# Attention of a hybrid decoder layer: two score slots of three PSUM banks with one exp of 1536 columns each, and the causal mask written into P by GpSimd

## The edit

A slot becomes three banks, taken from the run of all 544 banks of the 16 heads, so that a slot can hold the end of one head and the start of the next: 182 slots, the last of them with one bank. PSUM holds two slots instead of three, one exp covers 1536 columns, and there are four P tiles instead of five. The mask matmuls and their constant go; after the exp GpSimd writes zeros above the diagonal of the diagonal blocks in P, two blocks in one instruction where they fit, and the PV matmuls of that slot wait for it. The PV blocks of a chunk that begins in a slot in which another chunk ends are put off to the next turn, as before, and the exp that reuses that P tile now waits for that later turn. The transposes of q and k come in eighths, four to a turn. Scaling w_out moves from GpSimd to VectorE, into the turns of heads 11 and 12, and two tiles of w_up are fetched early in the attention.

```diff
-    NPT = 5
-    pt = [sb(B3.take(2048), 1024, BF16) for _ in range(NPT - 1)]
-    pt.append(sb(t2_o + 3 * 4096, 1024, BF16))
+    NPT = 4
+    pt = [sb(B3.take(3072), 1536, BF16) for _ in range(2)]
+    pt += [sb(t2_o + 8192 + 3072 * q_, 1536, BF16) for q_ in range(2)]
...
-    SLOTS = 17
-    NSL = 16 * SLOTS
+    BANKS = [(hg, parts) for hg in range(16) for parts in HEAD_BANKS]
+    SB = 3
+    NSL = -(-len(BANKS) // SB)
     LOOK = 3
...
+    last_turn = []
     for n in range(NSL):
+        ends = sorted(k_ for k_ in chunk_end if chunk_end[k_] == n)
+        last_turn.append(n)
+        for (hg, c, j, o_) in jobs(n):
+            later = bool(ends) and (hg, c) > ends[0]
+            PVJ[n + 1 if later else n].append((n, o_, hg, c, j))
+            if later:
+                last_turn[n] = n + 1
...
     for hg in range(15):
-        for grp in range(4):
-            TJ[SLOTS * hg + (3, 5, 8, 13)[grp]] = (hg + 1, grp)
+        t0 = -(-HB * hg // SB)
+        for q_ in range(8):
+            TJ[t0 + q_ + q_ // 4] = (hg + 1, q_ // 2, q_ % 2)
...
+    WOUT_AT = {HB * h_ // SB + q_: p_ for p_, (h_, q_) in enumerate(itertools.product((11, 12), (0, 5, 7, 10)))}
...
 def pool_program(e):
-        for p_ in range(8):
-            e.wait_ge(wout_in[p_ % 2], 16 * (p_ // 2 + 1))
...
-            e.tensor_tensor(out=woutb[:, p_, :], in0=stage[p_ % 2], in1=gtb[:, 0:1024], op=ALU.mult).then_inc(wout_sb, 1)
+        for n in range(NSL):
...
+            if DIAG[n]:
+                e.wait_ge(p_sb, n + 1)
+            for (a_, b_) in DIAG[n]:
+                if b_ is None:
+                    select(pt[n % NPT][:, a_:a_ + 128], ALU.is_ge, 0.0, 1, -1).then_inc(msk_sb, 1)
+                else:
+                    two = pt[n % NPT][:, a_:2 * b_ - a_].rearrange("p (b c) -> p b c", b=2)[:, :, 0:128]
+                    e.affine_select(out=two, in_=two, pattern=[[0, 2], [1, 128]], compare_op=ALU.is_ge, fill=0.0, base=0,
+                                    channel_multiplier=-1).then_inc(msk_sb, 1)
...
 def pe_program(e):
-                if n >= 3:
-                    e.wait_ge(p_sb, n - 2)
+                if n >= 2:
+                    e.wait_ge(p_sb, n - 1)
...
-                        if diag:
-                            last = mm(bank[:, o_:o_ + 128], ident_b, tribias_b, False, True)
...
                 e.wait_ge(p_sb, m + 1)
-                for (m_, o_, c, j) in PVJ[m]:
+                if DIAG[m]:
+                    e.wait_ge(msk_sb, MASKED[m])
+                for (m_, o_, hg, c, j) in PVJ[m]:
...
 def act_program(e):
             if n >= NPT:
-                e.wait_ge(pv_ps, n - NPT + 2)
-            e.activation(out=pt[n % NPT], in_=psum[:, (n % 3) * 1024:(n % 3) * 1024 + 1024], func=AF.Exp).then_inc(p_sb, 1)
+                e.wait_ge(pv_ps, last_turn[n - NPT] + 1)
+            w_ = 512 * len(BANKS[SB * n:SB * n + SB])
+            e.activation(out=pt[n % NPT][:, 0:w_], in_=psum[:, (n % 2) * 1536:(n % 2) * 1536 + w_], func=AF.Exp).then_inc(p_sb, 1)
...
 def dve_program(e):
+            if n in WOUT_AT:
+                p_ = WOUT_AT[n]
+                e.wait_ge(wout_in[p_ % 2], 16 * (p_ // 2 + 1))
...
+                tt(woutb[:, p_, :], stage[p_ % 2], gtb[:, 0:1024], ALU.mult).then_inc(wout_sb, 1)
```

More of the change, by code:

```diff
@@ L1 @@
+import itertools
 import numpy as np
@@ L85, in build_program @@
     ones_b = sb(CA.take(256), 128, BF16)
-    tribias_b = sb(CA.take(256), 128, BF16)
     modfm = sb(CA.take(192), 48, F32)
@@ L156, in build_program @@
     kt = [sb(B3.take(4096), 2048, BF16) for _ in range(2)]
-    NPT = 5
-    pt = [sb(B3.take(2048), 1024, BF16) for _ in range(NPT - 1)]
-    pt.append(sb(t2_o + 3 * 4096, 1024, BF16))
+    NPT = 4
+    OT_O_ = (LIMIT - 8 * T * 2) // 64 * 64
+    pt = [sb(B3.take(3072), 1536, BF16) for _ in range(2)]
+    pt += [sb(t2_o + 8192 + 3072 * q_, 1536, BF16) for q_ in range(2)]
+    assert t2_o + 8192 + 2 * 3072 <= OT_O_
     oN = [sb(B3.take(4096), 2048, BF16).rearrange("p (i d) -> p i d", i=NT) for _ in range(2)]
@@ L252, in build_program, with jobs @@
                   + full(2, 9) + [[(2, 9), (2, 11)], [(2, 10), (3, 14)]] + full(3, 13) + [[(3, 13), (3, 15)]])
-    assert len(HEAD_BANKS) == 34
-    SLOTS = 17
-    NSL = 16 * SLOTS
+    HB = len(HEAD_BANKS)
+    assert HB == 34
+    BANKS = [(hg, parts) for hg in range(16) for parts in HEAD_BANKS]
+    SB = 3
+    NSL = -(-len(BANKS) // SB)
     LOOK = 3
+    last_slot = [(HB * (hg + 1) - 1) // SB for hg in range(16)]
     chunk_end = {}
-    for b_, parts in enumerate(HEAD_BANKS):
+    for b_, (hg_, parts) in enumerate(BANKS):
         for (c_, j_) in parts:
-            chunk_end[c_] = b_ // 2
+            chunk_end[(hg_, c_)] = b_ // SB
+    def jobs(n):
+        for b_, (hg, parts) in enumerate(BANKS[SB * n:SB * n + SB]):
+            o_ = b_ * 512
+            for (c, j) in parts:
+                yield hg, c, j, o_
+                o_ += min(512, 512 * (c + 1) - 128 * j)
     PVJ = [[] for _ in range(NSL + 1)]
+    last_turn = []
     for n in range(NSL):
[L266 to L273, removed]
+        ends = sorted(k_ for k_ in chunk_end if chunk_end[k_] == n)
[5 more added lines that the diff above has]
+                last_turn[n] = n + 1
     assert not PVJ[NSL]
@@ L277, in build_program @@
         for job in PVJ[n]:
-            first_job.setdefault((n // SLOTS, job[2]), job)
+            first_job.setdefault(job[2:4], job)
     TJ = {}
     for hg in range(15):
-        for grp in range(4):
-            TJ[SLOTS * hg + (3, 5, 8, 13)[grp]] = (hg + 1, grp)
+        t0 = -(-HB * hg // SB)
+        for q_ in range(8):
+            TJ[t0 + q_ + q_ // 4] = (hg + 1, q_ // 2, q_ % 2)
     TURNS = max(TJ) + 1
-    t_before = {n: sum(1 for n_ in TJ if n_ < n) + 4 for n in TJ}
+    DIAG = []
+    for n in range(NSL):
+        offs = [o_ for (hg, c, j, o_) in jobs(n) if j >= 4 * c]
+        DIAG.append([])
+        while offs:
+            a_ = offs.pop(0)
+            b_ = offs[0] if offs and 2 * offs[0] - a_ <= 512 * SB else None
+            if b_ is not None:
+                offs.pop(0)
+            DIAG[n].append((a_, b_))
+    MASKED = list(itertools.accumulate(len(d) for d in DIAG))
+    WOUT_AT = {HB * h_ // SB + q_: p_ for p_, (h_, q_) in enumerate(itertools.product((11, 12), (0, 5, 7, 10)))}
     def span(c, j):
@@ L296, in closed @@
     def closed(n):
-        hg, s_ = n // SLOTS, n % SLOTS
-        return [(hg, c) for c in range(4) if chunk_end[c] == s_]
+        return sorted(k_ for k_ in chunk_end if chunk_end[k_] == n)
     GM = [list(range(sum(GSZ[:g]), sum(GSZ[:g + 1]))) for g in range(len(GSZ))]
@@ L365, in build_program @@
     qk_ps, qk_sb = S("qk_ps"), S("qk_sb")
-    s_ps, p_sb, pv_ps = S("s_ps"), S("p_sb"), S("pv_ps")
+    s_ps, p_sb, msk_sb, pv_ps = S("s_ps"), S("p_sb"), S("msk_sb"), S("pv_ps")
     den_sb, o_sb = S("den_sb"), S("o_sb")
@@ L429, in pool_program @@
         e.memset(tri_f, 1.0).then_inc(k_pool, 1)
-        e.memset(res1, 0.0).then_inc(k_pool, 1)
         e.wait_ge(k_pool, 1)
@@ L434, in pool_program @@
         select(tri_f, ALU.is_ge, 0.0, 1, -1).then_inc(k_pool, 1)
[L435 to L438, removed]
+        e.wait_ge(k_pool, 4)
         e.tensor_copy(out=ident_b, in_=ident_f).then_inc(k_pool, 1)
@@ L547, in pool_program @@
                         gain(n - 3)
-        for p_ in range(8):
-            e.wait_ge(wout_in[p_ % 2], 16 * (p_ // 2 + 1))
-            if p_ == 0:
-                e.wait_ge(pv_ps, 8 * SLOTS)
-                e.wait_ge(mod_sb, 12)
-            e.tensor_tensor(out=woutb[:, p_, :], in0=stage[p_ % 2], in1=gtb[:, 0:1024], op=ALU.mult).then_inc(wout_sb, 1)
-        for m in range(3):
-            e.dma_start(out=wupb[m], in_=wup_v[:, m]).then_inc(wup_in[m], 16)
+        for n in range(NSL):
+            if n == 4:
+                for m in range(2):
+                    e.dma_start(out=wupb[m], in_=wup_v[:, m]).then_inc(wup_in[m], 16)
+            if DIAG[n]:
[7 more added lines that the diff above has]
+                                    channel_multiplier=-1).then_inc(msk_sb, 1)
+        e.wait_ge(pv_ps, NSL)
+        e.dma_start(out=wupb[2], in_=wup_v[:, 2]).then_inc(wup_in[2], 16)
         for uc, (m, half) in enumerate(UNITS):
@@ L584, in ada @@
             return last
-        e.wait_ge(k_pool, 15)
+        e.wait_ge(k_pool, 12)
         e.wait_ge(k_dve, 2)
@@ L674, in pe_program, with qk_transposes @@
                 last.then_inc(gate_ps, 1)
-        def qk_transposes(hg, grp):
+        def qk_transposes(hg, grp, lo, hi):
             QS, KS, VS, W, h = head_cfg(hg)
             src = QS if grp // 2 == 0 else KS
-            if hg == 8 and grp == 0:
+            if hg == 8 and grp == 0 and lo == 0:
                 e.wait_ge(gain_sb, 32)
@@ L685, in qk_transposes @@
                 e.wait_ge(cum_sb, 27)
-            for s_ in range(8):
+            for s_ in range(lo, hi):
                 last = e.transpose(out=pbank_bf(7)[0:W, s_ * 128:(s_ + 1) * 128],
```

(47 more changed lines are left out.)

## The program it belongs to

```python
hn = rms_norm(x, g_mix) * (1 + sc1) + sh1          # sc, sh, gt from silu(c) @ w_ada + b_ada
proj = hn @ w_in                                   # 8 MoBA heads and 8 FoX heads of 64
# MoBA: causal attention; of the 256-key blocks in the past each query keeps its best 3
# FoX: causal attention with a bias cum[q] - cum[k] from a forget gate
s = where(k_pos <= q_pos, s, NEG_INF)
o = softmax(s) @ v
x = x + gt1 * (concat(o) @ w_out)
hn = rms_norm(x, g_ffn) * (1 + sc2) + sh2
u = conv3(hn @ w_up)                               # causal, depthwise
a, val = split(u)
x = x + gt2 * ((silu(a) * val) @ w_down)
```

## Baseline

| what | before |
|---|---|
| time, median of 3 runs | 1144.92 us (1143.83 to 1147.43) |
| time of the profiled execution | 1144.96 us |
| its span on the slowest core | 1143.4 us |
| busy TensorE | 1058.8 us (93%) |
| busy VectorE | 619.9 us (54%) |
| busy ScalarE | 566.3 us (50%) |
| busy GpSimd | 241.6 us (21%) |
| exps of the attention (x272) | 252.3 us busy, 8.9 us idle before them |
| causal mask matmuls | 16 in each of 16 heads |

### Its profile

How to read it: one execution, slowest core, us unless ns; L and a number is a source line. 1 busy time by engine, 2 the same in 40 slices (tenths; PEclk the granted TensorE clock), 3 DMA queues, 4 the chain that set the end, 5 groups by cost and what they waited for, 6 DMA issues and landing times.

```text
span 1143.4 us, 21918 instructions; the slowest of 8 cores (1135.4 to 1143.4 us)
## 1 busy us (share of the span) xinstructions
PE 1058.8 (93%) x7776; PEld 593.1 (52%) x7776; DVE 619.9 (54%) x952; ACT 566.3 (50%) x770; POOL 241.6 (21%) x288
## 2 busy tenths in 40 slices
PE   0998999989869999999979979999999999999998
PEld 0994555443347776676644544444444444444443
DVE  1015743476734333332314436997498747875985
ACT  2006733433359999998965564451044304430430
POOL 1002436543200000033000001432033301430330
PEclk9959999999969999998989999999999999999999
DMA  9904543542201111047550011422034202420315
GB/s 246 288 1 117 143 75 57 94 65 47 38 1 21 20 17 20 17 118 163 138 148 1 1 37 38 111 56 38 1 92 77 49 5 56 92 38 1 74 54 241
DMA packets 34937, 82.76 MB, mean 72 GB/s; under 512 B 19472, under 2 KB 19472, under 8 KB 32400
## 3 DMA queue, kind: packets, MB, share of 16 engines
q1 hardware_dynamic: 29504, 55.13, 16.5%
q0 software_dynamic: 5328, 26.23, 14.3%
HBM read 94.99 MB, written 8.39 MB: 90 GB/s over the span
## 4 chain that ended last, share of the span: by engine, by line
PE 76%; DVE 10%; issue 7%; ACT 3%; DMA 2%; DVEq 1%; SPq 0%; ACTq 0%
PE psum L573 64%; PE psum L738 7%; DVE arena L1154 4%; DVE arena L913 3%; DMA arena<-w_ada 2%; DVE arena L1011 2%; PE psum L687 2%; PE psum L602 2%; PE psum L777 1%; ACT arena L840 1%; ACT arena L889 1%; DVE arena L980 1%; ACT arena L825 1%; DVE arena L1113 0%; PE psum L661 0%
## 5 line engine op out<-in xcount | busy, mean ns | idle before, releaser
L573 PE MATMUL psum<-arena 128*128 128x512 bf16 (+11 forms) x4768 | 947.4, 348 | 51.8 <-DMA arena<-w_ada 27.1
L573 PEld LDWEIGHTS psum<-arena 128*128 128x128 bf16 (+5 forms) x4768 | 439.2, 111 | 455.6 <-issue 81.6
L913 DVE TENSOR_TENSOR arena<-psum,arena 128x1024 f32<-128x1024 f32 (+7 forms) x253 | 174.5, 704 | 182.5 <-PE psum L573 160.6
L872 ACT ACTIVATE arena<-psum 128x1024 bf16<-128x1024 f32 x272 | 252.3, 1081 | 8.9 <-PE psum L573 8.5
L1154 DVE SCALAR_TENSOR_TENSOR arena<-psum,arena 128x1023 f32<-128x1023 f32 (+1 forms) x176 | 224.5, 1279 | 43.8 <-ACT arena L905 33.8
L567 POOL TENSOR_TENSOR arena<-arena 128x1024 bf16<-128x1024 f32 x44 | 107.6, 2446 | 466.0 <-ACT arena L875 256.6
L905 ACT ACTIVATE arena<-psum,arena 128x1024 f32<-128x1024 f32 x88 | 105.7, 1201 | 78.5 <-PE psum L573 60.7
L738 PEld LDWEIGHTS psum<-arena 128*128 128x128 bf16 x2176 | 97.5, 98 | 52.5 <-issue 17.8
L738 PE MATMUL psum<-arena 128*128 128x65 bf16 x2176 | 111.5, 194 | 9.4 <-DVE arena L913 7.3
L904 ACT ACTIVATE arena<-psum 128x2 f32<-128x2 f32 x44 | 7.5, 171 | 190.7 <-PE psum L573 185.5
L1113 DVE RECIPROCAL arena<-psum 128x4 f32<-128x4 f32 x64 | 11.7, 182 | 147.6 <-PE psum L738 147.6
(11 more groups left out here) (85 smaller groups left out, 378.3 us busy)
## 6 DMA issues: line engine op xcount, KB each, us to landing
arena<-x SPq DMA_DIRECT2D x32, 512.0 KB, 15.0
arena<-w_up POOLq DMA_DIRECT2D x22, 512.0 KB, 5.3
arena<-w_down SPq DMA_DIRECT2D x22, 512.0 KB, 3.7
arena<-w_ada SPq DMA_DIRECT2D x4, 2048.0 KB, 31.4
arena<-w_ada POOLq DMA_DIRECT2D x8, 1024.0 KB, 11.3
out<-arena SPq DMA_DIRECT2D x16, 512.0 KB, 2.7
arena<-w_in POOLq DMA_DIRECT2D x6, 1024.0 KB, 14.2
arena<-w_out SPq DMA_DIRECT2D x8, 512.0 KB, 4.5
```

Source lines behind the costliest of these rows:

```text
L573: return e.matmul(out, lhsT=lhsT, rhs=rhs, start=start, stop=stop)
L872: e.activation(out=pt[n % NPT], in_=psum[:, (n % 3) * 1024:(n % 3) * 1024 + 1024], func=AF.Exp).then_inc(p_sb, 1)
L913: return e.tensor_tensor(out=out, in0=in0, in1=in1, op=op)
```

## Expected

ScalarE was taken to set the attention's pace: exps 243 us, stalls 19 and other waits 5 sum to 267 us against 261 before, so 6 us slower: 1151 us, range 1137 to 1164.

## Measured

The kernel now needs 1.9% more time.

The changed kernel takes 1170.32 us (median of 4 runs, 1167.29 to 1171.28), the kernel before 1146.18 us in runs beside it. The ratio is 1.0193, 95% interval [1.0158, 1.0227]: 1.9% slower. The profiled execution took 1170.66 us; its span on the slowest core is 1169.1 us, where before it was 1143.4.

What follows compares the result with a forecast made beforehand.

Steps and rivals of the forecast that it cites:

- The stalls of ScalarE: Attention, slots where a chunk ends: exp n waits for PV of slot n-3, about 53 times at 0.35 us, 19 us.
- TensorE's pieces of such a turn: Turns after a chunk's end: scores 0.65, transposes 0.3, PV 0.4 to 0.65, signalling 0.3, 1.5 to 1.9 us against 1.34.
- The exps: ScalarE in the attention: 181.3 exps of 1536 columns, one every 1.34 us, make 243 us, 9 under 252.
- the price of 512 more columns: Wider exp on ScalarE: 418 ns more, 1201 - 783 for the same function, added to 0.924 us.
- Other waits: ScalarE in the attention: chunk evictions behind w_out on VectorE and the shorter slack, put at 5 us.
- The masks cost nothing: Attention: GpSimd's masks have over a turn to finish, so they cost nothing.

## Afterwards

### Why the prediction was right in its direction and wrong in its size

The forecast was 1151 us, 6 us slower, with a range of 1137 to 1164. The kernel takes 1170, 24 us slower. The main cause is the one that it named, undersized: with two score slots and only four P tiles (the buffers that hold the exps of a slot), the exp that reuses a P tile waits for PV matmuls that TensorE does only after the scores of the exp's own slot. With a fifth P tile added and the attention otherwise unchanged, the kernel took 1152.0 us, 18 us less, and the waits of the exps for PV, 27.2 us in the changed kernel, were gone. The kernel before with four P tiles and its three slots of two banks took 1152.0 us, 0.3% slower than with five: it needs both the two wide slots and the missing tile.

Point by point:

- **The stalls of ScalarE, forecast at 19 us in about 53 turns of 0.35 us: right in kind and number, too short.** There are 52, and they take 27.2 us, 0.52 each. The forecast summed TensorE's pieces of such a turn, scores, transposes, PV and signalling, to 1.5 to 1.9 us. In a turn with 22 PV blocks and no transposes the chain has 0.14 us from the end of an exp to the first matmul, 0.81 for the scores to their last column, 0.69 for PV and 0.07 to the start of the next exp, 1.71 in all, against 1.34 for an exp. Turns like that one are as short as forecast: 11 of the 52, with no transposes and no wait for VectorE, cost 0.36 us each. But 20 with transposes alone cost 0.51 each, and 21 in which TensorE also had to wait for VectorE to evict the chunk before cost 0.62 each, one of them 1.00 us with 0.45 us of such a wait in front of the put-off PV blocks. The forecast had put the evictions into a separate 5 us and not into these turns.
- **The exps, forecast at 243 us: too low.** They are busy for 250.2 us, 2 us under before and not 9. The forecast had 1.34 us from start to start, with the price of 512 more columns (418 ns) taken from rows of another function, and that holds back to back: two in a row take 2.79 us, so the second starts 1.34 us after the first. But an exp that starts after a hole has no exp to overlap with, and that costs 1.45 - 1.34 = 0.11 us each time. Read start by start on the slowest core, 120 exps start before the one ahead has ended, 1.34 us after its start on average, and 61 start only when it has ended: an estimated 6.7 us, and 243 + 6.7 is 249.7. Only a part of that is due to the stalls: with five P tiles 41 still start so, and the exps were busy for 248.1 us, 1.6 less than the same 181 of the changed kernel (249.7). The Trainium skill, in "ScalarE: Activation LUTs", section "What ACT_TABLE_LOAD costs", gives 186 ns + 0.833 ns a column for an ACTIVATE with immediate scale and bias, and 93 ns of overlap back to back. This trace agrees on the length of the wide one (1452 to 1466 ns beside an estimated 1466 by that formula of the Trainium skill); the one of 1024 columns took 1081 ns beside an estimated 1039. Where the two differ, the measured figures stand. Both overlapped by more than 93 ns: fourteen narrow ones took 12.94 us before the change, (12.94 - 1.08) / 13 = 0.912 from start to start, an overlap of 169 ns, and the wide one overlaps by about 0.11 us. So there was less to save than a fixed cost for each exp suggests.
- **Other waits at 5 us: right in size, partly by luck.** The exps' waits for scores are 4.2 us. But the chunk evictions that the forecast counted here stand in the stalls above.
- **The masks cost nothing: right.** No core has a wait of TensorE for GpSimd in the attention of the changed kernel.
- **Nothing said of the time after the attention: a term that was missing.** It takes 3 us more. The third w_up tile is fetched at the end of the attention, beside the last transposes of its output, for which the output projection waits. Over the eight cores the wait is 3.6 to 4.1 us before the change, 6.5 to 7.4 with this one tile beside them, 8.9 to 10.8 with two (the kernel with five P tiles) and 3.5 to 3.9 when that kernel fetches w_up after the transposes. With that and five P tiles the kernel took 1146.0 us, ratio 0.998 [0.9965, 1.0000] to the kernel before.

So the steps that failed are two terms of the sum, and one that was left out. The stalls, put at 19 us, measured 27, since most of the turns that make them also hold a wait for a chunk eviction or transposes; the exps, put at 243 us, measured 250, since an exp that starts after a hole has no overlap; and the time behind the attention, put at nothing, grew by 3. With the other waits at 4 us and not 5, these make 18 of the 19 us between the forecast and the measured time. The sum of the forecast is 267 us for the attention, the measured one 281.8 on the slowest core and 276.8 on the fastest, beside 261.2 and 256.3 before.

A test that tried to remove the same wait in another way gained only part: with PV two slots behind the scores instead of three, and four P tiles, the waits for PV fell to 2.2 us, but waits for scores of 22.3 us took their place, and the time was 1164.3 us.

### What to carry to other kernels

Fewer, wider slots buy the fixed part of an instruction and pay with slack: count for each buffer which turn frees it and where that turn's work stands in the other engine's order, because a buffer that is freed after the work of the very turn that wants it closes a ring. Add up such a ring with everything that can stand in it, a third engine's eviction too. Before widening, measure how much of the fixed part the pipeline already hides: the distance from start to start, not the length of one, is what can be saved. A transfer moved to the end of a stage should not run beside the transfer that the next stage waits for.

### What the runs showed of the hardware that was not expected

- The transposes by DMA of the last attention output are slowed by other transfers issued at the same time: the wait for them is 3.5 to 3.9 us alone, 6.5 to 7.4 beside one 512 KB tile of w_up and 8.9 to 10.8 beside two, on the eight cores.
- Back to back, exps from PSUM overlap by a good part of their length, and the shorter ones by more: 1081 ns each but 0.912 us from start to start at 1024 columns (fourteen in 12.94 us), 1452 to 1466 ns and 1.34 us at 1536.
- GpSimd writes zeros above the diagonal of one 128x128 bf16 block in 303 ns and of two in one instruction in 441 ns, by the mean of 54 and 101 of them in the changed kernel.
